# Reordering compression tokens, a third convolution slot and later loads in a hybrid decoder layer

### Which function is being tuned?

```python
# B=16, T=2048, D_MODEL=1024, D_FF=2816; mLSTM 4 heads x 128; NSA 8 query heads, 2 kv groups x 64
CMP_BLOCK, CMP_STRIDE, CMP_HIDDEN = 32, 16, 256

def swiglu(x, w1, w3, w2):
    return (jax.nn.silu(x @ w1) * (x @ w3)) @ w2

def compress_blocks(x, pe, w1, b1, w2):          # x (B, T, G=2, 64)
    n_cmp = (T - CMP_BLOCK) // CMP_STRIDE + 1    # 127
    idx = jnp.arange(n_cmp)[:, None] * CMP_STRIDE + jnp.arange(CMP_BLOCK)[None, :]
    blk = x[:, idx] + pe[:, None, :]
    flat = blk.transpose(0, 1, 3, 2, 4).reshape(B, n_cmp, G, CMP_BLOCK * Dh)
    return jax.nn.silu(flat @ w1 + b1) @ w2      # w1 (2048, 256), w2 (256, 64)

def hybrid_mixer(h, ...):
    proj = h @ w_in                              # q,k,v,o,i,f of the mLSTM; q,kc,vc,ks,vs,kw,vw,g of NSA
    qk = silu(causal_conv(concat(mq, mk), conv_w))   # 4 taps along time, per channel
    hm = head_rmsnorm(mlstm_chunkwise(...)) * sigmoid(mo)
    hn = native_sparse_attention(...)            # compressed, selected and window branches
    return jnp.concatenate([hm, hn], axis=-1) @ w_out

x = x + 0.5 * swiglu(rmsnorm(x), ffn1...)
x = x + hybrid_mixer(rmsnorm(x), ...)
x = x + 0.5 * swiglu(rmsnorm(x), ffn2...)
out = rmsnorm(x)
```

### What does the change do?

Two new steps `ck` for each sequence, one for the key and one for the value tokens, let VectorE copy the compression tokens from `kvc` to a new tile `kvr`, sorted by their place in the stride of 16; the matmuls of `ca` then read 127 neighbouring elements. The cost by which the plan spaces `ca` goes from 5.0 to 3.0, and `ck` has 1.5. The convolution's tiles `cacc` and `qpre` have three slots where they had two. In the second FFN the loads of the next block's x are issued 24 steps after the norm of their tile, which was 12. Loads of down weights of the FFN, in the part of the plan with halves, are issued 30 + 20q steps after the last use of their buffer, which was 12 + 8q. The load of the second group of mLSTM values is issued after the second `ma` step, and not with the first group.

```diff
--- before.py
+++ after.py
@@ -249,8 +249,9 @@
     out = [(("gap", s, 0), 40.0 if s else 8.0)]
     if s == 0:
         out.append((("cb",), 6.0))
+    out += [(("ck", s, kv), 1.5) for kv in range(2)]
     for kv in range(2):
-        out += [(("ca", s, kv, hc), 5.0) for hc in range(2)] + [(("cc", s, kv), 1.5)]
+        out += [(("ca", s, kv, hc), 3.0) for hc in range(2)] + [(("cc", s, kv), 1.5)]
     out.append((("gap", s, 1), 14.0))
     out.append((("ma", s, 0), 2.5))
     out.append((("ma", s, 1), 2.5))
@@ -446,7 +447,7 @@
         row_b = at.alloc("row_b", [4, 512])
         row_c = at.alloc("row_c", [4, 512])
         row_m = at.alloc("row_m", [4, 512])
-        cacc = [at.alloc(f"cacc{i}", [128, 512]) for i in range(2)]
+        cacc = [at.alloc(f"cacc{i}", [128, 512]) for i in range(3)]
         vst = [at.alloc(f"vst{i}", [128, 4, 130], BF16) for i in range(2)]
         sgst = [at.alloc(f"sgst{i}", [128, 512], BF16) for i in range(2)]
         vvst = [at.alloc(f"vvst{i}", [128, 4, 66], BF16) for i in range(2)]
@@ -457,7 +458,7 @@
         wo_off = ar.off
         wo = ar.alloc("wo", [128, 8, D], BF16)
         at = Arena(nc, wo_off, ar.off)
-        qpre = [at.alloc(f"qpre{i}", [128, 515]) for i in range(2)]
+        qpre = [at.alloc(f"qpre{i}", [128, 515]) for i in range(3)]
         stage = [at.alloc(f"stage{i}", [128, 512], BF16) for i in range(6)]
         at = Arena(nc, wo_off + 14336, ar.off)
         gnh = at.alloc("gnh", [128, 512])
@@ -470,6 +471,7 @@
         cth = ac.alloc("cth", [128, 2, 128])
         chb = ac.alloc("chb", [128, 2, 128])
         chid = ac.alloc("chid", [128, 2, 2, 128], BF16)
+        kvr = [ac.alloc(f"kvr{i}", [128, 2, 8, 128], BF16) for i in range(2)]
         ac = Arena(nc, att, cap)
         mv = [ac.alloc(f"mv{i}", [128, 4, 4, 130], BF16) for i in range(2)]
         msig = [ac.alloc(f"msig{i}", [128, 4, 512], BF16) for i in range(2)]
@@ -524,7 +526,7 @@
         aa_free, aa0_held, aa1_held = {}, [], []
         cslot, cslot_free, stslot, stslot_free = {}, {}, {}, {}
         n_dense = n_tt = n_conv = n_st = 0
-        c_held, st_held = [None] * 2, [None] * 6
+        c_held, st_held = [None] * 3, [None] * 6
         freed_by = {"u": "u_used", "v": "product", "y": "added", "wo": "added", "pf": "evacuated", "pg": "evacuated", "pt": "evacuated"}
         for st in plan:
             k = st[0]
@@ -566,8 +568,8 @@
                     aa0_held = aa1_held = [("scaled", st)]
             if k == "pf":
                 if st[3] in CONV:
-                    cslot[st], cslot_free[st] = n_conv % 2, c_held[n_conv % 2]
-                    c_held[n_conv % 2] = ("pc",) + st[1:]
+                    cslot[st], cslot_free[st] = n_conv % 3, c_held[n_conv % 3]
+                    c_held[n_conv % 3] = ("pc",) + st[1:]
                     n_conv += 1
             if k == "pc" or (k == "pf" and st[3] not in CONV):
                 b = n_st % 6
@@ -677,7 +679,7 @@
                 if n + 1 < len(fbs):
                     if ff == 0:
                         p = pos["pf", s, b, PAIRS[2 + i // 2][0], i % 2]
-                    later(p + (7 if ff == 0 else 12), "x" if fbs[n + 1][0] == 0 else "xm", fbs[n + 1][1], fbs[n + 1][2], i)
+                    later(p + (7 if ff == 0 else 24), "x" if fbs[n + 1][0] == 0 else "xm", fbs[n + 1][1], fbs[n + 1][2], i)
         for n in range(len(w13_units)):
             if n < n_first:
                 later(pos[w13_units[n][0]], "w13_back", n)
@@ -688,7 +690,7 @@
                 if n < 3:
                     later(pos[w2_units[n][1]], "w2_back", n, q)
                 else:
-                    later(pos[w2_end(n - 1, q)] + (1 if w2_units[n][0][0] == "p" else 12 + 8 * q), "w2", n, q)
+                    later(pos[w2_end(n - 1, q)] + (1 if w2_units[n][0][0] == "p" else (30 + 20 * q if ("h",) + w2_units[n][1] in pos else 12 + 8 * q)), "w2", n, q)
         for st in plan:
             if st in stslot:
                 later(pos[st] + 2, "stage", st)
@@ -704,6 +706,8 @@
                 later(max(pos[st], pos.get(ahead, 0) + 2) + 0.5, "att", st)
             if st[0] == "ma" and st[2] >= 2:
                 later(pos["ma", st[1], st[2] - 2] + 1, "mload", st[1], st[2])
+                if st[2] == 2:
+                    later(pos["ma", st[1], 1] + 2, "mvload", st[1], 1)
                 if st[2] % 4 == 0 and st[2] >= 8:
                     later(pos["ma", st[1], st[2] - 2] + 2, "mvload", st[1], st[2] // 4)
             if st[0] == "mf" and st[2] % 4 == 3:
@@ -879,11 +883,11 @@
                     for ev in pp_free[st]:
                         pe.wait_ge(*ev)
                     pe.wait_ge(f"cw1_in{kv}", s)
-                    pe.wait_ge(f"kvc_in{kv}", s)
+                    pe.wait_ge("cmp_step", ("ck", s, kv))
                     for g in range(2):
                         for j in range(16):
                             ins = e.matmul(pp[:, g, 0:127], lhsT=cw1[kv][:, j, hc * 128:(hc + 1) * 128],
-                                           rhs=kvc[kv][:, g, 2 * j:2 * j + 16 * 126 + 1:16], start=(j == 0), stop=(j == 15))
+                                           rhs=kvr[kv][:, g, j % 8, j // 8:j // 8 + 127], start=(j == 0), stop=(j == 15))
                     ins.then_inc(*pe.inc("scored", st))
                 elif k == "cc":
                     _, s, kv = st
@@ -1047,7 +1051,7 @@
                             if tail_kept(old):
                                 act.wait_ge("halo", (("pf",) + old[1:], 1))
                             act.wait_ge("conv_staged", old)
-                        if n_in_block(st) < 2:
+                        if n_in_block(st) < 3:
                             act.wait_ge("summed", ("y", 0, s, b, 1, 7, 1))
                         act.wait_ge("const_sp", 0)
                         e.copy(out=qpre[cslot[st]][:, 3:515], in_=d[:, :])
@@ -1293,6 +1297,12 @@
                     e.tensor_tensor(out=cbias[:], in0=pp[:, :, 0:2], in1=b1_t[:], op=ALU.add).then_inc(*dve.inc("cmp_step", "bias"))
                     dve.wait_ge("cmp_step", "bias")
                     e.tensor_scalar(out=cbias_h[:], in0=cbias[:], scalar1=0.5, scalar2=None, op0=ALU.mult).then_inc(*dve.inc("cmp_bias", st))
+                elif k == "ck":
+                    _, s, kv = st
+                    dve.wait_ge(f"kvc_in{kv}", s)
+                    for g in range(2):
+                        ins = e.tensor_copy(out=kvr[kv][:, g], in_=kvc[kv][:, g, :].rearrange("p (c j two) -> p j c two", two=2, j=8)[:, :, :, 0])
+                    ins.then_inc(*dve.inc("cmp_step", st))
                 elif k == "ca":
                     _, s, kv, hc = st
                     dve.wait_ge("cmp_tanh", st)
@@ -1738,6 +1748,7 @@
                         sp.wait_ge(f"stage_out{t}", st_held[t][1])
                     sp.wait_ge("convolved", c_held[0])
                     sp.wait_ge("convolved", c_held[1])
+                    sp.wait_ge("convolved", c_held[2])
                     if q == 7:
                         sp.wait_ge("mo_staged", ("pt", nseq - 1, 1, 7, 1))
                     e.dma_start(out=wo[:, q, :], in_=wob_d[:, q, :]).then_inc(*sp.inc(f"wo_in{q}", 0, 16))
@@ -1777,9 +1788,9 @@
                             sp.wait_ge(f"row_out{q}", (s, 1, 1))
                         e.dma_start(out=mdec[:].rearrange("p h c -> p (h c)"), in_=bass.AP(dec_d.tensor, s * 64, [[0, 128], [1, 64]])
                                     ).then_inc(*sp.inc("mdec_in", s, 16))
-                        for m in range(2):
-                            mload(sp, s, m)
-                            mvload(sp, s, m)
+                        mload(sp, s, 0)
+                        mvload(sp, s, 0)
+                        mload(sp, s, 1)
                     else:
                         sp.wait_ge("m_out", ("mf", s, 15))
                         sp.wait_ge("msig_out0", (s, 2))
```

### Where does the old version spend its time?

The page is one execution under the profiler, slowest core; times in us unless marked ns, Lnnn a source line. Parts: engine busy times, 40 slices in busy tenths (PEclk is TensorE's granted clock), DMA queues, the critical chain, the costliest instruction groups (busy, mean ns, idle before and its releaser), DMA issues.

```text
span 3118.2 us, 55969 instructions; the slowest of 8 cores (3062.7 to 3118.2 us)
## 1 busy us (share of the span) xinstructions
PE 2887.9 (93%) x17568; PEld 1338.8 (43%) x17568; DVE 1578.2 (51%) x3126; ACT 1299.1 (42%) x2337; POOL 573.7 (18%) x1142
## 2 busy tenths in 40 slices
PE   6998899989899989999898998968999899999998
PEld 3444444444454444444444443434444444444443
DVE  3335543464387564345665542656433655556334
ACT  3015610264244566444666521444444654445101
POOL 2001100011022323222221100223322421022000
PEclk9999999999899999999999998989999999999999
DMA  8786763464577455568364222774322522134221
GB/s 200 169 180 175 203 161 87 124 197 133 103 150 158 160 159 148 118 122 160 110 180 136 75 92 69 178 210 119 90 72 74 192 72 76 67 93 166 81 78 61
DMA packets 156997, 405.30 MB, mean 130 GB/s; under 512 B 19592, under 2 KB 75400, under 8 KB 149192
## 3 DMA queue, kind: packets, MB, share of 16 engines
q1 hardware_dynamic: 147512, 355.83, 39.2%
q0 software_dynamic: 9200, 45.90, 10.0%
HBM read 353.65 MB, written 115.39 MB: 150 GB/s over the span
## 4 chain that ended last, share of the span: by engine, by line
PE 69%; DVE 8%; DMA 8%; issue 5%; ACT 5%; SPq 3%; POOL 1%; DVEq 0%; ACTq 0%; POOLq 0%
PE dense L784 33%; PE dense L797 17%; PE aa L990 3%; PE dense L822 3%; PE pp L963 3%; PE dense L852 2%; PE pp L885 2%; PE dense L862 2%; ACT pt L1150 2%; DVE cacc L1224 2%; DMA out<-xs 2%; PE pp L966 2%; DMA mr<-row 1%; PE xp L811 1%; ACT cacc L1054 1%
## 5 line engine op out<-in xcount | busy, mean ns | idle before, releaser
L784 PE MATMUL dense<-hT,w 128*128 128x512 bf16 x5632 | 1343.8, 384 | 25.2 <-DMA w<-w13b 11.4
L784 PEld LDWEIGHTS dense<-hT,w 128*128 128x128 bf16 x5632 | 511.3, 99 | 608.4 <-issue 100.0
L1150 ACT ACTIVATE pt<-pp 128x1024 bf16<-128x1024 f32 (+4 forms) x576 | 477.4, 829 | 487.6 <-PE pp L963 250.0
L1020 ACT ACTIVATE tt<-dense 128x512 f32<-128x512 f32 x352 | 210.0, 597 | 702.4 <-PE dense L784 700.6
L1165 DVE SCALAR_TENSOR_TENSOR tt<-tt,dense 128x512 f32<-128x512 f32 x352 | 240.7, 684 | 366.9 <-ACT tt L1020 366.3
L1186 DVE TENSOR_TENSOR aT<-tt,dense 128x512 bf16<-128x512 f32 x352 | 241.8, 687 | 165.9 <-PE dense L784 153.2
L1196 DVE SCALAR_TENSOR_TENSOR xs<-dense,xs 128x512 f32<-128x512 f32 x256 | 176.3, 689 | 287.4 <-PE dense L797 286.6
L797 PE MATMUL dense<-w2b,aT 128*128 128x512 bf16 x1024 | 283.3, 380 | 0.0
L822 PE MATMUL dense<-hT,w 128*128 128x512 bf16 x1024 | 246.3, 390 | 22.3 <-ACT cacc L1054 18.6
L797 PE MATMUL dense<-w2a,aT 128*128 128x512 bf16 x1024 | 265.0, 381 | 0.0
L1381 DVE TENSOR_TENSOR pt<-pt,mask 128x1024 bf16<-128x1024 bf16 x224 | 144.1, 644 | 197.6 <-ACT pt L1150 190.2
(11 more groups left out here) (167 smaller groups left out, 2753.0 us busy)
## 6 DMA issues: line engine op xcount, KB each, us to landing
w<-w13b SPq DMA_DIRECT2D x154, 512.0 KB, 4.2
xs<-x SPq DMA_DIRECT2D x32, 512.0 KB, 5.6
w2b<-w2b SPq DMA_DIRECT2D x16, 1024.0 KB, 10.6
xm<-xs SPq DMA_DIRECT2D x32, 512.0 KB, 2.7
fm<-stage SPq DMA_DIRECT2D x128, 128.0 KB, 3.7
xs<-xm SPq DMA_DIRECT2D x32, 512.0 KB, 5.2
out<-xs SPq DMA_DIRECT2D x32, 512.0 KB, 3.5
w2a<-w2b SPq DMA_DIRECT2D x14, 1024.0 KB, 7.6
```

Source lines behind the costliest of these rows:

```text
L784: ins = e.matmul(d[:, :], lhsT=w13[sl][:, 0 if k == "u" else 1, q, :], rhs=hT[:, q, h * 512:(h + 1) * 512], start=(q == 0), stop=(q == 7))
L1020: e.activation(out=t[:], in_=dense[bank[st]][:, :], func=AF.Tanh, scale=0.5).then_inc(*act.inc("tanhed", st))
L1150: e.activation(out=pt[n % 3][0:r, :, c0:c1], in_=pp[0:r, :, c0:c1], func=AF.Exp, scale=SC_N).then_inc(*act.inc("exped", st))
```

### What were the times without the change?

| | |
|---|---|
| time, median of 3 (lowest to highest) | 3147.32 us (3109.36 to 3198.28) |
| time of the profiled execution, and span of its slowest core | 3119.77 us, 3118.2 us |
| spans of the eight cores | 3062.7 to 3118.2 us |
| mean granted TensorE clock of the cores | 0.974 to 0.983 |
| busy TensorE matmul / VectorE / ScalarE / GpSimd | 93% / 51% / 42% / 18% |
| bytes moved by the slowest core | 405.30 MB, mean 130 GB/s |

### What was predicted before the run?

TensorE, busy 93% of the span, was taken as the bound. 34 + 10 - 2 + 10 + 12 + 10 = 74 us off 3119.8 gave about 3046, stated as 3055 us, range 3000 to 3108.

### What happened to the run time?

Run time went down by 3.5%.

| | before | after |
|---|---|---|
| median of all runs, 4 each (lowest to highest) | 3128.34 us (3106.28 to 3198.28) | 3000.57 us (2997.73 to 3393.5) |
| time of the profiled execution | 3119.77 us | 3002.62 us |
| spans of the eight cores | 3062.7 to 3118.2 us | 2951.0 to 3001.1 us |
| mean granted TensorE clock of the cores | 0.974 to 0.983 | 0.987 to 0.994 |

The ratio of after to before is 0.9652, with a 95% interval of 0.9624 to 0.968. It is taken over undisturbed runs alone, which lie at 3106 to 3109 us before and 2998 to 3003 us after; the medians above also hold slower ones, such as the run of 3393.5 us, in which four cores had a granted clock of 0.82 to 0.83.

The account below looks back on a forecast made before the run.

Parts of the forecast that it names:

- a dense matmul of this size costs 100 ns: Compression: the 256 strided matmuls, 60.3 us, would take 26 us at the mLSTM score matmuls' price; 34 us gained on TensorE.
- the clock gives back some 10 us: FFN work between the strided compression matmuls, at granted clock 0.71 to 0.84, would regain some 10 us with a busier array.
- copies on VectorE cost 2 us: Compression: eight new copies, about 1 us each, mostly hide; one can hold VectorE up where tokens land late: minus 2 us.
- a third slot returns about 10 us, VectorE's order of work keeps the rest: Convolution: dense matmuls wait 18.6 and 9.5 us for evacuations held by two slots; a third returns about 10 us.
- later loads return 22 us: Moving mLSTM value and down-weight loads later returns 10 us (1930 to 1960); moving x loads returns 12 us (2060 to 2120).
- the loads arrive too late: Block boundaries: later x and down-weight loads miss first use, costing 15 us at four; with copies, 3135 us; no separate chance.
- The starting point: Whole kernel: 74 us off the profiled 3119.8 gives about 3046, raised to 3055 because the timed median stood above that run.

### Why the time fell by more than was forecast

The kernel took 0.9652 (0.9624 to 0.968) of the time before, about 3000 us against 3108: 108 us gained. The forecast was 3055 us (3000 to 3108), from a sum of 74 us: 42 for the compression, 22 for the loads, 10 for the slots. Measured alone they gave 68, 15 and 32 us. The direction held, and so did the mechanisms of the strided reads and of the crowded load queue; the step on the slots did not. That the range holds the median of 3000.57 us is luck: it does so by 0.6 us, and two of the four runs lie below 3000 us.

**The main cause is the stride at which TensorE read the compression tokens.** With only that stride changed, and nothing copied, the kernel read other tokens than it needs and gained 60 us (ratio 0.9808, 0.9787 to 0.9829). With the copies and plan costs but the old stride it gained 8 us (ratio 0.9973). The sorted copy as a whole, alone, gained 68 us (0.9782), three convolution slots alone 32 us (0.9898), the later loads alone 15 us (0.9951).

The timeline of PE before and after shows the stride's direct part (start us, us, engine, line, operation, count). Before, amid the first compression:

```profile
765.22 4.08 PE L885 MATMUL pp<-kvc,cw 128*128 128x127 bf16 x17
```

and after:

```profile
740.30 1.91 PE L889 MATMUL pp<-kvr,cw 128*128 128x127 bf16 x31
```

One matmul every 4.08/17 = 0.24 us with the stride, one every 1.91/31 = 0.062 us without: 44.6 us over 256 of them.

**Step "a dense matmul of this size costs 100 ns": mis-sized.** The forecast took the price from the mLSTM's score matmuls, 12.8 us for 128, and so 34 us of gain. Those come four at a time, and such a group of four lasts 0.39 us by the timeline, of which a single one takes 0.22 us. The compression issues 32 in a row, 1.96 us for all of them, so that this fixed part is spread wider, and they cost 15.7/256 = 61 ns each. The term was 44.6 us.

**Step "the clock gives back some 10 us": right in mechanism, roughly right in size.** In each of the five kernels with strided matmuls the granted clock fell amid them, to 0.67 to 0.76 in its lowest window of 20 us, also in one where TensorE was busy 60 of 60 us with the DMA engines 16 to 23% busy. In the three kernels that read densely it was 1.00 amid these matmuls. From 760 to 800 us, groups of PE before:

```profile
L784 PE MATMUL dense<-hT,w 128*128 128x512 bf16 x72 | 21.3, 464 | 0.0
```

and with the stride alone changed:

```profile
L784 PE MATMUL dense<-hT,w 128*128 128x512 bf16 x160 | 35.5, 379 | 0.0
```

An unchanged FFN matmul cost 21.3/72 = 296 ns beside strided ones and 35.5/160 = 222 ns beside dense ones. Over the whole span and on one core, the stride alone gave back 10.6 us in these FFN matmuls and 12.2 us in all work other than the compression's.

**Step "copies on VectorE cost 2 us": right for the copies, with the plan costs left out.** A copy takes 1.08 us, as estimated, and made TensorE wait once, 1.4 us. But the smaller plan costs that come with the copies space the steps anew, and the sum put them at nothing; copies and plan costs together gained 8 us (4 to 13). With them TensorE waited 11.1 to 14.6 us for the norms' results after the first 60 us, over the eight cores, and 20.1 to 22.2 us before. The two were not run apart.

**Step "a third slot returns about 10 us, VectorE's order of work keeps the rest": wrong, it returned 32 us (23 to 40).** Before, ScalarE waited 89.4 us in 34 times for VectorE to let go of a slot, and TensorE 28.1 us for ScalarE. With the slots alone changed, the first wait is gone from the trace and the second is 2.6 us, while the wait for the evacuation of plain projection tiles grew from 1.3 to 9.5 us: 17 us less in all. VectorE kept its order of work, and with a third slot ScalarE had somewhere to write. The forecast counted only the wait that named the evacuation, 28.1 us, and took about a third of it. It left out what hung on it: the unchanged projection matmuls took 239.2 us with the slots alone and 246.2 us before (means of the six cores whose traces hold every matmul). That makes 24 of the 32 us; where the rest arose is open.

**Step "later loads return 22 us": too large, they returned 15 us (9 to 21).** The order in the one load queue did matter: alone, the change cut the wait for mixer tiles from 20.6 to 13.1 us on the slowest core, and from 12.3 to 21.4 us to 4.2 to 13.1 us over all eight. But at the block boundary TensorE was still busy only 21.8 of 40 us, with the DMA engines 82 to 100% busy. The crowd stayed, as the forecast said of the stores, and kept more of the idle time than the forecast allowed for.

**Step "the loads arrive too late", the rival to the gain:** it did not come about; the later loads alone made the kernel faster, and the parts add up, 3.69% alone and 3.48% together.

**The starting point.** The forecast subtracted 74 us from a profiled run of 3119.8 us and then added 9 us because the median of three runs was higher. The ratio's runs of the kernel before lay at 3106 to 3109 us, so this addition went the wrong way: 3108 - 74 is 3034.

The Trainium skill, page "SBUF — State Buffer", in the note on cachelines of "Door 1: The DMA port swizzle", says that SBUF lines are 16 bytes long, that a line wants two or more hits, and that 8 bf16 is the farthest stride that is free. The stride here is 16 bf16 elements, so by that rule every element would open a new line. The measured 0.24 us against 0.062 us agrees with it in direction; no run here tried a stride of 8, so it is not shown that the lines are the cause.

### What carries over to other kernels?

If the moving operand of many matmuls is read at a wide stride, compare their issue interval in the timeline with a dense group of equal length, and price a sorted copy on an engine with room: here 8 copies of 1.08 us freed 44.6 us of TensorE and about 12 us of clock besides. Take the dense price from a run of matmuls as long as yours, not from short groups. When a step's cost in the plan changes, count the new spacing as a term of its own: here it came with 8 us. When an evacuating engine's own waits name a buffer, a further buffer can be worth more than TensorE's wait for that engine: here 32 us gained, where that wait was 28.1 us.

### What did the runs show of the hardware?

TensorE can be busy without a gap and still lose its clock: with strided matmuls between FFN matmuls it was busy 20.0 of 20 us in three windows in a row at a granted clock of 0.75 to 0.81, a mix of its two levels, 1.2 and 2.4 GHz. Ahead of them, in denser work, it had 1.00; with the same matmuls reading densely it kept 1.00. A single strided matmul lasts about 410 ns by the trace, one with dense reads about 220.
